# A top-256 selection in two phases, with gate projections moved behind it

## The diff under test

The selection takes 128 of each half (16 rounds on 2052 columns). Then it compares the 128th values of the two halves. The half whose 128th is larger leads; its remaining scores are spread over both partitions of the row, 1028 columns each, and 16 more rounds run on those. The result is four sorted lists of 128 per row, which a bitonic merge of seven stages and two joins turn into one list. There are five chunks of indices in place of four. All eight gate pairs now stand in the interleaving behind the lists (`FRONT = 0`, before: three of them in front). The prompt's indexer projections (`kiP`, `kw`, `qiP`) come after the first two GLU groups, and their weights are loaded a second time. The core of the diff:

```diff
+FRONT = 0
-    jobs = [job for gate in GATES[3:] for job in gate] + [("cv", 0), ("croot", 0)]
+    jobs = [job for gate in GATES[FRONT:] for job in gate] + [("cv", 0), ("croot", 0)]
...
-    jobs += [("kiP",)] + [("kw", t) for t in range(PT)]
-    for g in range(2):
-        jobs += [("qiP", g, c) for c in range(2)]
     jobs += [("state", s) for s in range(2)]
     for g in range(2):
         for kind in "ba":
             for c in range(2):
                 jobs += [(kind + "P", g, c), (kind + "S", g, c)]
+        if not g:
+            jobs += [("kiP",)] + [("kw", t) for t in range(PT)]
+            jobs += [("qiP", i, c) for i in range(2) for c in range(2)]
...
-    jobs += [job for gate in GATES[:3] for job in gate]
+    jobs += [job for gate in GATES[:FRONT] for job in gate]
...
-WGROUPS = ([(C_KI, 72, ("kw", PT), ("kw", PT - 1)), (C_QI, GW, ("qiS", 0), ("qiP", 0, 1)), (C_QI + GW, GW, ("qiT", 0), ("qiP", 1, 1))]
+WGROUPS = ([(C_KI, 72, ("kw", PT), ("kw", PT)), (C_QI, GW, ("qiS", 0), ("qiS", 0)), (C_QI + GW, GW, ("qiT", 0), ("qiS", 0))]
+           + [(C_KI, 72, ("kiP",), ("kw", PT - 1))] + [(C_QI + g * GW, GW, ("qiP", g, 0), ("qiP", g, 1)) for g in range(2)]
...
-CHUNKS = [(0, 80), (80, 160), (160, 224), (224, TOPS)]
-MAP_AT = {1: 21, 2: 46}
+CHUNKS = [(0, 80), (80, 128), (128, 192), (192, 232), (232, TOPS)]
+MAP_AT = {0: 11, 1: 27, 2: 44, 3: 50}
+FIRST = TOPS // 2
+SPLIT = HALF // 2
...
-            physical_rows(0)
             for c in range(PCONV):
                 conv(c)
-            physical_rows(3)
+            physical_rows(len(CHUNKS) - 1)
...
-            for r in range(TOPS // 8):
-                m = vals[:, r * 8:r * 8 + 8]
-                step(V.max(m, work))
-                V.max_index(idxu[:, r * 8:r * 8 + 8], m, work)
-                step(V.match_replace(work, m, work, TAKEN))
...
+            def rounds(src, r0, r1, inside, beyond=None):
+                for r in range(r0, r1):
+                    m = vals[:, r * 8:r * 8 + 8]
+                    step(V.max(m, src))
+                    ins = V.max_index(idxu[:, r * 8:r * 8 + 8], m, src)
+                    if r + 1 < TOPS // 8:
+                        ins = V.match_replace(src, m, src, TAKEN)
+                    step(ins)
+                    for n, (c0, c1) in enumerate(CHUNKS):
+                        if c1 == r * 8 + 8:
+                            page_lists(n, inside, beyond)
+
+            rounds(work, 0, FIRST // 8, C["par"])
...
+            V.tensor_copy(rest[lo, 1, 0:SPLIT], work[hi, 0:SPLIT])
+            step(V.tensor_copy(rest[hi, 1], work[lo, SPLIT:]))
+            step(V.tensor_scalar(rest[:, 1], rest[:, 1], other, None, ALU.mult))
+            V.scalar_tensor_tensor(rest[lo, 0, 0:SPLIT], work[lo, 0:SPLIT], mine[lo], rest[lo, 1, 0:SPLIT], ALU.mult, ALU.add)
+            step(V.scalar_tensor_tensor(rest[hi, 0], work[hi, SPLIT:], mine[hi], rest[hi, 1], ALU.mult, ALU.add))
+
+            rounds(rest[:, 0], FIRST // 8, TOPS // 8, lost, (at_page, at_key))
...
             dve.wait_ge(row_ready, len(CHUNKS))
...
+            gap, turn = FIRST // 2, 0
+            while gap:
...
+                V.tensor_tensor(fl, v0, v1, ALU.is_lt)
+                V.tensor_tensor(fe, v0, v1, ALU.is_equal)
+                V.tensor_tensor(dr, row_a, row_b, ALU.subtract)
+                step(V.tensor_tensor(dk, key_a, key_b, ALU.subtract))
+                step(V.scalar_tensor_tensor(fe, dk, 0.0, fe, ALU.is_gt, ALU.mult))
+                V.tensor_tensor(to[:, :, 0], v0, v1, ALU.max)
+                step(V.tensor_tensor(fl, fl, fe, ALU.add))
+                V.tensor_tensor(to[:, :, 1], v0, v1, ALU.min)
+                V.tensor_tensor(dk, dk, fl, ALU.mult)
+                step(V.tensor_tensor(dr, dr, fl, ALU.mult))
+                V.tensor_tensor(key_a, key_a, dk, ALU.subtract)
+                V.tensor_tensor(key_b, key_b, dk, ALU.add)
+                V.tensor_tensor(row_a, row_a, dr, ALU.subtract)
+                step(V.tensor_tensor(row_b, row_b, dr, ALU.add))
+                gap, turn = gap // 2, 1 - turn
+            later(yv, ykr, ev[turn][:, ::-1], c_kr[:, :, ::-1])
+            V.tensor_tensor(final[:, :, second], ykr, d, ALU.subtract).then_inc(lists_ready, 1)
```

More of the change, by code:

```diff
@@ L471 @@
     _kind = _g[2][0]
-    GROUP_OF[{"kw": ("ki",), "qiT": ("qi", 1)}.get(_kind, (_kind.rstrip("PS"),) + _g[2][1:2])] = _n
+    GROUP_OF[{"kw": ("kiS",), "qiS": ("qiS", 0), "qiT": ("qiS", 1)}.get(_kind, (_kind.rstrip("PS"),) + _g[2][1:2])] = _n
 WKINDS = ("qiP", "kiP", "kw", "bP", "bS", "aP", "aS", "kP", "kS", "qP", "qS", "v", "gcP", "gcS", "gaP", "gaS",
@@ L482, in group_of @@
     if kind in ("kiP", "kw"):
-        return GROUP_OF[("ki",)]
+        return GROUP_OF[("kiS",) if job == ("kw", PT) else ("ki",)]
     if kind in ("abP", "abS"):
@@ L1405, in _ @@
                     pe.wait_ge(drained, after("hT", PT, 1))
-                    pe.wait_ge(w_in_[GROUP_OF[("qi", 1)] % WSLOTS], 16)
-                    mm = paired_rows(ps, hT, [slot_of("qi", i) for i in range(2)])
+                    pe.wait_ge(w_in_[GROUP_OF[("qiS", 1)] % WSLOTS], 16)
+                    mm = paired_rows(ps, hT, [slot_of("qiS", i) for i in range(2)])
                 elif kind == "qiT":
@@ L1982, in _ @@
-            step(V.tensor_tensor(c0, c0, c1, ALU.add))
-            dve.wait_ge(row_ready, len(CHUNKS))
[L1984 to L1989, removed]
@@ L1990, in _, with page_lists @@
-            step(V.tensor_tensor(k0, k0, c0, ALU.mult))
-            step(V.tensor_tensor(k0, k0, k1, ALU.add))
+            def page_lists(n, inside, beyond):
+                c0, c1 = CHUNKS[n]
+                sub = idxu[:, c0:c1]
+                V.tensor_scalar(L[5].bitcast(U32)[:, c0:c1], sub, 63, None, ALU.bitwise_and)
+                step(V.tensor_scalar(L[4].bitcast(U32)[:, c0:c1], sub, 6, None, ALU.logical_shift_right))
+                if beyond is None:
+                    step(V.tensor_copy(page[:, c0:c1], L[4].bitcast(U32)[:, c0:c1]))
+                    V.tensor_scalar(key[:, c0:c1], sub, 2.0, inside, ALU.mult, ALU.add)
+                else:
+                    step(V.tensor_scalar(page[:, c0:c1], L[4].bitcast(U32)[:, c0:c1], 1.0, beyond[0], ALU.mult, ALU.add))
+                    V.tensor_scalar(key[:, c0:c1], sub, 2.0, beyond[1], ALU.mult, ALU.add)
+                if n:
+                    dve.wait_ge(row_ready, n)
+                V.tensor_tensor(view(hot_at, (PAGES, c1 - c0)), page[:, c0:c1].unsqueeze(1).to_broadcast([P, PAGES, c1 - c0]),
+                                C["pagecol"].unsqueeze(2).to_broadcast([P, PAGES, c1 - c0]), ALU.is_equal).then_inc(page_ready, 1)
+                step(V.tensor_scalar(L[6][:, c0:c1], L[5].bitcast(U32)[:, c0:c1], 2.0, inside, ALU.mult, ALU.add))
@@ new lines, in _ @@
+            rounds(work, 0, FIRST // 8, C["par"])
+            won, lost, mine, other, parity, at_page, at_key, vb, kb, tie = [sm[:, i:i + 1] for i in range(10)]
+            lo, hi = slice(0, NS), slice(NS, P)
+            V.tensor_copy(vb[lo], vals[hi, FIRST - 1:FIRST])
+            step(V.tensor_copy(kb[lo], key[hi, FIRST - 1:FIRST]))
+            V.tensor_tensor(tie[lo], vals[lo, FIRST - 1:FIRST], vb[lo], ALU.is_equal)
+            V.tensor_tensor(won[lo], vals[lo, FIRST - 1:FIRST], vb[lo], ALU.is_gt)
@@ new lines, in _ @@
+            step(V.tensor_tensor(kb[lo], key[lo, FIRST - 1:FIRST], kb[lo], ALU.is_lt))
+            step(V.tensor_tensor(tie[lo], tie[lo], kb[lo], ALU.mult))
+            step(V.tensor_tensor(won[lo], won[lo], tie[lo], ALU.add))
+            step(V.tensor_copy(won[hi], won[lo]))
+            step(V.tensor_scalar(lost, won, -1.0, 1.0, ALU.mult, ALU.add))
+            V.tensor_copy(mine[lo], won[lo])
+            V.tensor_copy(mine[hi], lost[hi])
+            V.tensor_copy(other[lo], lost[lo])
+            V.tensor_copy(other[hi], won[hi])
@@ new lines, in _ @@
+            V.tensor_scalar(at_page, C["par"], float(SPLIT // 64), None, ALU.mult)
+            step(V.scalar_tensor_tensor(at_key, C["par"], 2.0 * SPLIT, lost, ALU.mult, ALU.add))
+            rest = view(tbuf_at, (2, WORK - SPLIT))
+            V.memset(rest[lo, :, SPLIT:], TAKEN)
+            V.tensor_copy(rest[lo, 1, 0:SPLIT], work[hi, 0:SPLIT])
+            step(V.tensor_copy(rest[hi, 1], work[lo, SPLIT:]))
+            step(V.tensor_scalar(rest[:, 1], rest[:, 1], other, None, ALU.mult))
+            V.scalar_tensor_tensor(rest[lo, 0, 0:SPLIT], work[lo, 0:SPLIT], mine[lo], rest[lo, 1, 0:SPLIT], ALU.mult, ALU.add)
@@ new lines, in _ @@
+            step(V.scalar_tensor_tensor(rest[hi, 0], work[hi, SPLIT:], mine[hi], rest[hi, 1], ALU.mult, ALU.add))
+            rounds(rest[:, 0], FIRST // 8, TOPS // 8, lost, (at_page, at_key))
+            spare = view(work_at, (16, FIRST))[lo]
+            kr = lst[:, 1:3, :]
+            final = lst[lo, 5:7, :]
+            bkr, bv, yv, ykr, d = spare[:, 0:2], spare[:, 2], spare[:, 3], spare[:, 4:6], spare[:, 6:8]
```

(40 more changed lines are left out.)

## The program it belongs to

```python
def sparse_attention_sample(q, k_new, v_new, qi, ki_new, wi, cache_k, cache_v, cache_kidx, page_table, layer):
    ...
    idx, valid = select_keys(indexer_scores(qi, wi, ki_all), q_pos, topk)   # topk = 256 of 4096 + 8
    ...
    kg = jnp.where(sel, cache_k[layer, phys, off], gather_rows(k_new, nidx))
    vg = jnp.where(sel, cache_v[layer, phys, off], gather_rows(v_new, nidx))
    return attend_selected(q, kg, vg, valid)
```

## Where the time went without the edit

| what | value |
|---|---|
| time, median of 3 runs | 1366.74 us (1366.11 to 1367.15) |
| the profiled execution's own time | 1368.69 us |
| its span | 1366.9 us |
| TensorE busy | 1212.3 us (89%) |
| VectorE busy | 766.6 us (56%) |
| GpSimd busy | 573.2 us (42%) |
| ScalarE busy | 411.5 us (30%) |
| mean granted TensorE clock | 0.943 |

### Profiler output for the unedited kernel

The page is one execution under the profiler, slowest core; times in us unless marked ns, Lnnn a source line. Parts: engine busy times, 40 slices in busy tenths (PEclk is TensorE's granted clock), DMA queues, the critical chain, the costliest instruction groups (busy, mean ns, idle before and its releaser), DMA issues.

```text
span 1366.9 us, 18796 instructions
## 1 busy us (share of the span) xinstructions
PE 1212.3 (89%) x7242; PEld 746.4 (55%) x7242; DVE 766.6 (56%) x1414; ACT 411.5 (30%) x852; POOL 573.2 (42%) x518
## 2 busy tenths in 40 slices
PE   3799999989499877878999899999898999999986
PEld 2525677777345443335666468877654544554532
DVE  1529999999987987886554134342522212222216
ACT  2550124354265476763212212231101111111110
POOL 3100067878776665757766000000133443443420
PEclk8899999999799997989999999998999999999988
DMA  9501321223266565758988420372099999999935
GB/s 326 188 27 35 93 62 62 62 83 113 76 200 190 159 199 155 225 175 247 307 279 267 143 98 31 101 308 85 24 365 422 395 417 394 364 415 420 402 122 199
DMA packets 92839, 281.46 MB, mean 206 GB/s; under 512 B 17959, under 2 KB 50551, under 8 KB 81799
## 3 DMA queue, kind: packets, MB, share of 16 engines
q1 hardware_dynamic: 54672, 165.64, 32.3%
q0 software_dynamic: 35520, 111.22, 24.7%
q10 hardware_dynamic: 2559, 3.40, 0.8%
HBM read 300.94 MB, written 23.11 MB: 237 GB/s over the span
## 4 chain that ended last, share of the span: by engine, by line
PE 46%; DVE 25%; DMA 12%; POOL 7%; issue 4%; ACT 3%; SPq 1%; POOLq 0%; DVEq 0%; ACTq 0%
PE ps L1514 8%; POOL arena L1045 7%; DVE arena L1958 6%; DVE arena L1957 5%; DVE arena L1959 5%; PE ps L1145 5%; PE ps L1538 5%; DMA arena<-scr_x,arena 5%; PE ps L1139 5%; PE ps L1358 4%; PE ps L1350 3%; DMA arena<-in_cache_kv,arena 2%; DMA arena<-in_w_dn,arena 2%; PE ps L1227 2%; DMA arena<-in_w_in 2%
## 5 line engine op out<-in xcount | busy, mean ns | idle before, releaser
L1045 POOL DMA_INDIRECT arena<-in_cache_kv,arena x256 | 267.6, 1045 | 123.4 <-issue 74.1
L1139 PE MATMUL ps<-arena 128*128 128x288 f32 (+2 forms) x1120 | 296.4, 426 | 1.1 <-ACT arena L1689 1.1
L1139 PEld LDWEIGHTS ps<-arena 128*128 128x128 f32 (+1 forms) x1120 | 210.2, 190 | 85.0 <-issue 30.0
L1514 PE MATMUL ps<-arena 128*64 128x256 f32 x1568 | 191.0, 386 | 5.6 <-DMA arena<-in_w_gu 3.3
L1514 PEld LDWEIGHTS ps<-arena 128*64 128x64 f32 x1568 | 109.6, 138 | 83.7 <-issue 27.4
L1095 POOL DMA_INDIRECT scr_ypair<-arena x49 | 50.6, 1033 | 182.3 <-ACT arena L1891 167.9
L1088 POOL DMA_INDIRECT arena<-scr_x,arena x49 | 49.8, 1017 | 182.8 <-DVE arena L2345 168.2
L1612 ACT ACTIVATE arena<-ps 128x256 f32<-128x256 f32 (+5 forms) x138 | 57.8, 429 | 203.1 <-PE ps L1350 66.0
L1024 POOL TENSOR_TENSOR arena<-arena 128x816 f32<-128x816 f32 x58 | 103.0, 1776 | 18.3 <-ACT arena L1630 11.7
L1538 PE MATMUL ps<-arena 128*64 128x512 f32 x392 | 98.0, 622 | 12.2 <-DMA arena<-in_w_dn,arena 12.2
L1145 PE MATMUL ps<-arena 128*128 128x256 f32 (+4 forms) x544 | 107.4, 361 | 0.9 <-ACT arena L1834 0.6
(11 more groups left out here) (350 smaller groups left out, 1690.9 us busy)
## 6 DMA issues: line engine op xcount, KB each, us to landing
arena<-in_w_gu SPq DMA_DIRECT2D x32, 2048.0 KB, 12.8
arena<-in_w_dn SPq DMA_DIRECT2D x32, 1024.0 KB, 15.2
arena<-in_w_in SPq DMA_DIRECT2D x20, 1024.0 KB, 5.5
arena<-scr_q SPq DMA_DIRECT2D x32, 256.0 KB, 4.5
arena<-in_cache_kv,arena POOLq DMA_INDIRECT x256, 4.0
arena<-in_w_o SPq DMA_DIRECT2D x4, 1024.0 KB, 5.4
arena<-in_w_pg SPq DMA_DIRECT2D x4, 1024.0 KB, 8.8
arena<-scr_ypair SPq DMA_DIRECT2D x4, 1024.0 KB, 8.0
```

The lines of the kernel that those rows point to most:

```text
L1045: pl.indirect_dma_start(unit_rows[:, 2 * j + t, half * H * HD:(half + 1) * H * HD], None, I["cache_kv"].rearrange("n (h d) -> (n h) d", h= ...
L1139: mm = nc.tensor.matmul(out, w[:, k], hT[:, k, a:b], start=(k == 0), stop=(k == KC - 1))
L1514: mm = nc.tensor.matmul(PS[2 + p % 2][64 * half:64 * half + 64, 0:2 * P], xT[:, p % 3, j, 64 * h:64 * h + 64], w[:, k, half, :], start=(k ...
```

## Timing with the edit

The kernel now needs 2.3% more time.

The changed kernel takes 1403.01 us (median of 10 runs, 1393.77 to 1405.94) against 1369.71 us for the kernel before on the same chips: ratio 1.0231, 95% interval 1.0207 to 1.0255. It is slower by 33 us. The profiled execution has a span of 1403.0 us against 1366.9 us.

What follows compares the result with a forecast made beforehand. Before attention VectorE was taken to set the pace, with TensorE idle 18.45 us waiting for the lists. Lists 10 to 18 us earlier, net 14 - 6, about 8 us less, gave 1358 us, range 1342 to 1374.

Steps and rivals of the forecast that it cites:

- Saving of the rounds: VectorE's selection before attention: sixteen rounds of three passes over 1028 instead of 2052 elements save about 51 us.
- Additions on VectorE: VectorE before the lists: hand-over 8 us, seven sorting stages 20 us, rest of merge and fifth chunk 8 us.
- The last row map: GpSimd's convolution adds precede its last row map; the last lists wait for GpSimd before the sort; no size given.
- Gates absorbed behind the lists: TensorE behind the lists: 24 us of gates mostly fill idle time at 480-600 us; attention grows some 6 us.
- The way to the other side: Slower end: gates stretch attention's first 120 us by 24 us against 12 us list gain: 1378 us, chance 0.21.

## Looking back

### Why the prediction was wrong

It foresaw 8 us less; 33 us more were measured. The main cause is that the lists came 13.1 us later (371.3 in place of 358.1 us) and not 10 to 18 us earlier: the operations that the change adds run beside GpSimd's convolution adds, and the sort stands behind GpSimd's last row map. With those adds cut to 64 of 816 columns the changed kernel had its lists at 347.9 us. Besides, the gates' move lengthened the attention by 16.0 us and not by 6. Each part was measured without the other. The new selection with the gates left in front (and the indexer projections in their later place) cost 21.8 us (1388.29 against 1366.45), the gates' move alone 15.6 us (1382.01).

**Saving of the rounds: right.** A pass over 1028 columns was put at 1.23 us and took 1.232, 1.223 and 1.214 us. About 51 us were to be saved in the rounds, and 52.4 us were.

**Additions on VectorE: failed, and with the row map below this is the larger cause.** Hand-over, sort and the rest were put at 8 + 20 + 8 = 36 us; 67 us came (18.3 for the hand-over, 13.2 more in chunk steps, 35.8 more behind the last chunk). The sort was sized rightly, 17.3 us for seven stages; it ran from 351.4 us, after GpSimd's last long add. The others were priced as if VectorE were alone. Beside GpSimd's convolution adds of 1.9 us each, a copy of 1028 columns took 2.32 us and an operation on 64 x 128 elements 1.99 us; with those adds cut to 64 of 816 columns the same two took 0.78 and 0.34 us. Over the whole way from the end of the first phase's rounds to the sort, the adds cost VectorE 34.7 us (128.6 against 93.9 us). The kernel before had few such operations: there the same cut brought the lists forward by only 3.9 us (358.13 to 354.25), in the changed kernel by 23.4 (371.3 to 347.9). The passes that the change saves are the ones that GpSimd does not touch; most of the operations that it adds ahead of the sort are ones that it does.

The Trainium skill, page "SBUF — State Buffer", section "SBUF: two separate sides", says that VectorE and GpSimd share one port pair under an exclusive lock held for a whole instruction, and that VectorE needs it in its two-port mode or, against a GpSimd instruction that reads SBUF, with two inputs in SBUF. The trace agrees: the copy of 1028 columns grew by 1.54 us and the operation on 64 x 128 elements by 1.65 us, most of one add (1.9 us), and the maximum passes at 1.23 us did not grow.

**The last row map: named, but not priced.** The prediction said that the last lists wait for GpSimd before the sort, and gave this no term. VectorE waited 5.30 us there. More weight has what stands behind that wait: 24.8 us of joins and sort, where the kernel before had under 5 us. GpSimd's last map ended only 7.0 us earlier than in the kernel before (346.3 in place of 353.3 us), and 20 us more of merging behind it make the 13 us.

GpSimd had no wait longer than 0.2 us from 191.5 us to the end of that map, so a VectorE that is never held up would not by itself have won back the 34.7 us. An estimate from these rows: with each of the 58 adds at its mean in the kernel before (1776 in place of 1903 ns) the map would end some 7 us earlier and the lists come at about 364 us, still behind 358. The other way round, without the wait for the map VectorE's own steps would give lists at about 366 us. By these estimates either limit is enough to make the lists late, and the run with short adds loosened both. In it VectorE was ready at 308.1 us, waited 14.91 us for the map, and still had that merge before it. So GpSimd limits the changed kernel twice, through the held-up operations and through the map.

**Gates absorbed behind the lists: failed as the change places them.** Of 24 us of TensorE work, 18 were to vanish in idle time between 480 and 600 us. The stretch from the offset transpose to the first output projection grew by 16.0 us in the changed kernel and by 19.3 us with the gates' move alone; with them put back in front of the changed selection it was 446.7 us, near the 448.8 of the kernel before. The idle time existed, but the branch jobs run in one order, and six more gates ahead of the convolution's normalisation delayed it and all that follows: with the gates' move alone the first matmul of the convolution's output came at 644.8 us in place of 594.2. TensorE's idle time was mostly moved and not filled: 52.0 us in that stretch in place of 56.8. With four gate pairs ahead and four behind the normalisation that matmul came at 594.3 us again, the same work took 452.5 us in place of 468.1, and the kernel 1372.04 against 1367.76 us, still not faster. Of these 15.6 us only 5.0 are idle time; 10.6 are busy time, the same matmuls at a mean granted clock of 0.94 in place of 0.91. The prediction had no term for the clock. Why it is lower with all gates ahead was not tried.

**The way to the other side.** The prediction's sentence on a slower end (gates stretching the attention by 24 us) gave 1378 us, above its own range, and chance 0.21; it kept the lists 12 us earlier even there. That both steps could fail together was not weighed, and 1374 us as the upper bound had no room for it.

What stays open: whether the new selection pays with the merge moved ahead of the last map, or with the adds elsewhere, was not tried, and the later place of the indexer projections was not run by itself. The run with short adds leaves out part of the convolution, and its lists, 6.4 us ahead of the old ones, had other products beside them (gates behind in the one, in front in the other), so that figure is a rough one.

### What to carry to other kernels

Price a new VectorE operation by a row of its own kind in the same stretch, beside the same GpSimd work. In the trace before, a 32-column operation at 1.88 us while GpSimd added, and its neighbour at 0.17 us as the last add ended, was the sign to be read; with the adds short the first of the two took 0.18 us.

```profile
320.65 24.39 POOL L1024 TENSOR_TENSOR arena<-arena 128x816 f32<-128x816 f32 x13
343.20 1.88 DVE L1963 TENSOR_SCALAR arena<-arena 128x32 uint32<-128x32 uint32 x1
344.99 0.17 DVE L1964 TENSOR_SCALAR arena<-arena 128x32 uint32<-128x32 uint32 x1
```

Ask also which engine's last piece releases the result: work that stands behind that release is paid in full, whatever was saved ahead of it.

Replacing a few long operations that run undisturbed by many short ones that don't can lose more than it saves. And idle time of an engine can take up moved work only if the order lets it: look at what stands behind the moved jobs in their own stream.

### What the runs showed of the hardware

- The top-8 passes are not slowed by GpSimd: 1.23 us over 1028 columns, in the changed kernel with its adds at full length (1232 ns) as with short ones (1232 ns).
- Two-input operations of 64 x 1 elements took 0.14 us or 1.46 to 1.88 us beside GpSimd's adds, and at most 0.26 us with the adds short: where they were held up, the price went with the length of the other engine's instruction, not with the size.
- The adds lengthen too: in the changed kernel a mean of 1903 ns and at most 3.49 us, in the one before 1776 ns and at most 1.94 us.
